# Last two experts' rows added on TensorE, the other 30 sums read back apart, and a final norm with ScalarE squares

## The diff under test

The last two experts' rows are no longer scattered to memory. Each is split into a high and a low part and multiplied on TensorE with a one-hot matrix from slots to tokens (`spots`), which puts their sum for 128 tokens into PSUM. The sums of the first 30 experts are read back from `acc_dram` once those have landed, and VectorE adds both and takes the row total with the same instruction. ScalarE takes the sum of squares about the mean in place of VectorE's statistics. The output rows of tiles 0 and 1 are filled with the norm's bias beforehand, and the scaled rows are added to them by a DMA with an add; tiles 2 and 3 get scale and bias on VectorE, and the last tile is stored in two halves from two queues. The last down products are ordered by halves of the columns.

```diff
+        sum_rows = gu_ring[:, 6:8, :].rearrange("p k (h n) -> p (k h) n", h=2)
+        final_rows = gu_ring[:, 4:6, :].rearrange("p k (h n) -> p (k h) n", h=2)
+        last_sums = (ps_gu[:, 2:4], ps_t[:], ps_y[:], ps_gu[:, 0:2])
...
 # SyncE
+            sp.dma_start(out[0, 0:FILLED * P, :], ln_b[0, 1].partition_broadcast(FILLED * P)).then_inc(out_filled, 16)
             sp.wait_ge(split_used, nth(E, (DN, KD // 2 - 2)) + 1)
             sp.dma_start(gain2, ln_g[0, 1].partition_broadcast(P)).then_inc(wide2_landed, 16)
             sp.dma_start(bias2, ln_b[0, 1].partition_broadcast(P)).then_inc(wide2_landed, 16)
...
-            sp.wait_ge(rows_added, 16 * E)
+            sp.wait_ge(low_ready, nth(E - 1, (GU, KD - 1)) + 1)
+            sp.wait_ge(rows_added, 16 * (E - 2))
             for t in range(NT):
-                sp.dma_start(xin[:, t, :], acc_dram[t * P:(t + 1) * P, :]).then_inc(sums_landed[t], 16)
-            for t in (*range(NT - 2), NT - 1, NT - 2):
-                sp.wait_ge(last_ready[t], 1)
-                sp.dma_start(out[0, t * P:(t + 1) * P, :], h1[:, t, :]).then_inc(out_stored, 16)
-            sp.wait_ge(out_stored, 16 * NT)
+                sp.dma_start(sum_rows[:, t, :], acc_dram[t * P:(t + 1) * P, :]).then_inc(sums_landed[t], 16)
+            for t in range(FILLED, NT - 1):
+                sp.wait_ge(last_ready, t - FILLED + 1)
+                sp.dma_start(out[0, t * P:(t + 1) * P, :], final_rows[:, t, :]).then_inc(out_stored, 16)
+            sp.wait_ge(last_ready, NT - FILLED + 1)
+            sp.dma_start(out[0, (NT - 1) * P:, BANK:], final_rows[:, NT - 1, BANK:]).then_inc(out_stored, 16)
...
 # ScalarE
-            weigh(slot[0:S, E - 1, 1:2], ps_gu[0:S, 0:2, :]).then_inc(y_ready, 1)
+            act.wait_ge(split_used, nth(E, (DN, 1)) + 1)
+            for n in range(2):
+                act.wait_ge(half_done, n + 1)
+                nc.scalar.activation(y_high[1][:, n, :], ps_gu[0:S, n, :], ACT.Copy, scale=slot[0:S, E - 1, 1:2])\
+                    .then_inc(y_high_ready, 1)
...
             for t in range(NT):
+                act.wait_ge(last_mean, t + 1)
+                nc.scalar.activation(last_sums[t], sum_rows[:, t, :].rearrange("p (b n) -> p b n", b=2), ACT.Square,
+                                     bias=neg_mean[:, t:t + 1], accum_out=squares[:, t:t + 1]).then_inc(last_squared, 1)
+                if t % 2 == 1:
+                    act.wait_ge(last_var, t // 2 + 1)
+                    nc.scalar.activation(std[:, t - 1:t + 1], var[:, t - 1:t + 1], ACT.Sqrt).then_inc(last_std, 1)
+                    act.wait_ge(last_rstd, t // 2 + 1)
+                    act.wait_ge(last_centred, t + 1)
+                    for u in (t - 1, t):
+                        if u < FILLED:
+                            nc.scalar.activation(final_rows[:, u, :], final_rows[:, u, :], ACT.Copy,
+                                                 scale=rstd[:, u:u + 1]).then_inc(last_scaled, 1)
+            act.wait_ge(last_ready, NT - FILLED)
+            act.dma_start(out[0, (NT - 1) * P:, 0:BANK], final_rows[:, NT - 1, 0:BANK]).then_inc(out_stored, 16)
...
 # GpSimd
-            for e in (E - 2, E - 1):
-                add_rows(e, e + 1, (e + 1) * 16)
...
-            pool.wait_ge(wide2_landed, 32)
-            for t in range(NT - 1):
+            pool.wait_ge(out_filled, 16)
+            for t in range(FILLED):
                 pool.wait_ge(last_scaled, t + 1)
-                nc.gpsimd.tensor_tensor(h1[:, t, :], h1[:, t, :], bias2, ALU.add).then_inc(last_ready[t], 1)
+                nc.gpsimd.dma_start(out[0, t * P:(t + 1) * P, :], final_rows[:, t, :], accum_op=ALU.add)\
+                    .then_inc(out_added, 16)
...
 # VectorE
+            def add_last(t):
+                dve.wait_ge(sums_landed[t], 16)
+                dve.wait_ge(last_spread, t + 1)
+                nc.vector.scalar_tensor_tensor(out=sum_rows[:, t, :], in0=sum_rows[:, t, :], scalar=1.0,
+                                               in1=last_sums[t].rearrange("p b n -> p (b n)"), op0=ALU.mult, op1=ALU.add,
+                                               accum_out=total[:, t:t + 1]).then_inc(last_summed, 1)
+                dve.wait_ge(last_summed, t + 1)
+                nc.vector.tensor_scalar(neg_mean[:, t:t + 1], total[:, t:t + 1], -1.0 / D, None, ALU.mult)\
+                    .then_inc(last_mean, 1)
...
             for t in range(0, NT, 2):
-                for u in (t, t + 1):
-                    dve.wait_ge(sums_landed[u], 16)
-                    moments(u, xin[:, u, :], last_step, last_stats)
-                nc.vector.tensor_scalar(var[:, t:t + 2], mv[:, t:t + 2, 1], LN_EPS, None, ALU.add).then_inc(last_var, 1)
+                add_last(t)
+                add_last(t + 1)
                 if t == 0:
                     dve.wait_ge(wide2_landed, 32)
-                centre(t, xin[:, t, :], gain2).then_inc(last_centred, 1)
-                dve.wait_ge(last_std, t // 2 + 1)
-                inverse_root(t, last_rstd, 2)
-                centre(t + 1, xin[:, t + 1, :], gain2).then_inc(last_centred, 1)
+                centre_last(t)
+                variances(t)
+                centre_last(t + 1)
+                inverse_roots(t)
             dve.wait_ge(last_centred, NT)
-            spread(NT - 1, bias2).then_inc(last_ready[NT - 1], 1)
+            dve.wait_ge(last_rstd, NT // 2)
...
+            for t in range(FILLED, NT - 1):
+                spread_last(t, slice(0, D))
+            spread_last(NT - 1, slice(0, BANK))
+            spread_last(NT - 1, slice(BANK, D))
...
 # TensorE
+            def spread_rows(t, n, b):
+                spot = spots[n][:, t * P:(t + 1) * P]
+                nc.tensor.matmul(last_sums[t][:, b, :], spot, y_high[n][:, b, :], start=(n == 0), stop=False)
+                return nc.tensor.matmul(last_sums[t][:, b, :], spot, y_low[n][:, b, :], start=False, stop=(n == 1))
+            pe.wait_ge(spots_ready, 2)
+            pe.wait_ge(y30_low_ready, 2)
+            for t in range(NT):
+                if t == NT - 1:
+                    pe.wait_ge(y_low_ready, 2)
+                for b in range(2):
+                    spread_rows(t, 0, b)
+                for b in range(2):
+                    pe.wait_ge(y_low_ready, b + 1)
+                    last = spread_rows(t, 1, b)
+                last.then_inc(last_spread, 1)
```

More of the change, by code:

```diff
@@ L56 @@
 WARM = 12
+FILLED = 2
 PARTS = 3
@@ L97 @@
 C_ALL = C_UP + 1
+C_ROW = C_ALL
+C_WITH_ROW = C_ROW + SEQ
 M_OWN = 0
@@ L106, in shape_constants @@
 def shape_constants():
-    c, m = np.zeros((P, C_ALL), np.float32), np.zeros((P, M_ALL), np.float32)
+    c, m = np.zeros((P, C_WITH_ROW), np.float32), np.zeros((P, M_ALL), np.float32)
     i = np.arange(P)
@@ L116, in shape_constants @@
     c[:, C_UP] = i % 4 >= 2
+    c[:, C_ROW:C_ROW + SEQ] = np.arange(SEQ) - ABSENT
     for g, win in enumerate(WINDOWS):
@@ L173, in trunk @@
         xg = sb("xg", [S, D])
+        token_row = sb("token_row", [S, SEQ])
+        total = sb("total", [P, NT])
+        neg_mean = sb("neg_mean", [P, NT])
+        squares = sb("squares", [P, NT])
         over_seq = sb("over_seq", [1, 2, NX], I32)
@@ L229, in trunk @@
         ident = cst[:, C_ID:C_ID + P]
+        sum_rows = gu_ring[:, 6:8, :].rearrange("p k (h n) -> p (k h) n", h=2)
+        final_rows = gu_ring[:, 4:6, :].rearrange("p k (h n) -> p (k h) n", h=2)
+        spots = [ht_high[0:S].rearrange("p k n -> p (k n)")[:, n * SEQ:(n + 1) * SEQ] for n in range(2)]
+        y_high = [ht_low[0:S].rearrange("p k n -> p (k n)").rearrange("p (b n) -> p b n", b=2),
+                  high[0:S, 0, 0:D].rearrange("p (b n) -> p b n", b=2)]
+        y_low = [low[0:S, 0, n * D:(n + 1) * D].rearrange("p (b n) -> p b n", b=2) for n in range(2)]
         ps_gu = ctx.enter_context(nc.psum_tensor("ps_gu", [P, 4, BANK], F32))
@@ L337, in trunk @@
         wide2_landed = sem("wide2_landed")
+        token_row_landed = sem("token_row_landed")
+        out_filled = sem("out_filled")
+        spots_ready = sem("spots_ready")
+        half_done = sem("half_done")
+        y30_high_ready = sem("y30_high_ready")
+        y30_low_ready = sem("y30_low_ready")
+        y_high_ready = sem("y_high_ready")
+        y_low_ready = sem("y_low_ready")
+        last_spread = sem("last_spread")
         sums_landed = [sem(f"sums_landed{t}") for t in range(NT)]
+        last_summed = sem("last_summed")
+        last_mean = sem("last_mean")
+        last_squared = sem("last_squared")
         table_loaded = sem("table_loaded")
-        last_step = sem("last_step")
-        last_stats = sem("last_stats")
         last_var = sem("last_var")
         last_std = sem("last_std")
+        last_step = sem("last_step")
         last_rstd = sem("last_rstd")
-        last_square = sem("last_square")
         last_centred = sem("last_centred")
         last_scaled = sem("last_scaled")
-        last_ready = [sem(f"last_ready{t}") for t in range(NT)]
```

(118 more changed lines are left out.)

## What the kernel has to compute

```python
def _layer_norm(x, g, b):
    mu = xf.mean(-1, keepdims=True)
    var = jnp.mean(jnp.square(xf - mu), -1, keepdims=True)
    return (xf - mu) * lax.rsqrt(var + LN_EPS) * g + b

# h: (1, 512, 1024) after the pooling layer's own norm
logits = xt @ router_w.T + router_b
top_v, top_e = lax.top_k(logits, 4)
gates = jax.nn.softmax(top_v, axis=-1)
# for each expert e and each of its tokens:
gu = xb @ wgu[e] + bgu[e]
hdn = (clip(gu[:, 1024:], -7, 7) + 1) * gate * sigmoid(1.702 * gate)   # gate = min(gu[:, :1024], 7)
y_e = (hdn @ wd[e] + bd[e]) * row_gate
# sum of a token's four y_e, then
h = _layer_norm(DEEPNORM_ALPHA * h + y, ln_g[i, 1], ln_b[i, 1])
```

## The kernel as it stood

| what | value |
|---|---|
| median of 3 runs | 1253.08 us (1251.27 to 1253.19) |
| the profiled execution's own time | 1251.08 us |
| span of the profiled execution | 1249.3 us |
| TensorE matmul busy | 1196.1 us (96%) |
| VectorE busy | 1087.0 us (87%) |
| ScalarE busy | 865.7 us (69%) |
| GpSimd busy | 216.2 us (17%) |
| memory traffic over the span | 348 GB/s |
| share of the chain that ended last | PE 95%, DVE 3%, DMA 1% |

### Its profile

The page is one execution under the profiler, slowest core; times in us unless marked ns, Lnnn a source line. Parts: engine busy times, 40 slices in busy tenths (PEclk is TensorE's granted clock), DMA queues, the critical chain, the costliest instruction groups (busy, mean ns, idle before and its releaser), DMA issues.

```text
span 1249.3 us, 18144 instructions
## 1 busy us (share of the span) xinstructions
PE 1196.1 (96%) x5678; PEld 968.9 (78%) x5679; DVE 1087.0 (87%) x819; ACT 865.7 (69%) x544; POOL 216.2 (17%) x112
## 2 busy tenths in 40 slices
PE   9979999999999999999999999999999999999970
PEld 6847888888888888888888888888888888888860
DVE  3767999999999999999999999999999999999965
ACT  3226777777777777777777777777777777777751
POOL 0100012122110222122211122222211122222112
PEclk8759999999999999999999999999999999999995
DMA  9757999999999999999999999999999999999813
GB/s 343 289 193 260 364 376 361 363 380 385 379 328 390 402 369 390 382 371 361 394 384 371 369 379 327 373 346 370 348 403 361 388 401 373 391 396 378 309 46 142
DMA packets 87946, 435.30 MB, mean 348 GB/s; under 512 B 13023, under 2 KB 14943, under 8 KB 55158
## 3 DMA queue, kind: packets, MB, share of 16 engines
q1 hardware_dynamic: 76208, 413.82, 86.3%
q0 software_dynamic: 8896, 17.02, 6.0%
q10 hardware_dynamic: 2822, 4.23, 1.0%
HBM read 419.56 MB, written 15.81 MB: 348 GB/s over the span
## 4 chain that ended last, share of the span: by engine, by line
PE 95%; DVE 3%; DMA 1%; ACT 0%; issue 0%; SPq 0%; POOLq 0%; ACTq 0%
PE ps_gu L388 20%; PE ps_gu L389 19%; PE ps_gu L391 19%; PE ps_y L406 9%; PE ps_y L412 9%; PE ps_y L408 9%; PE ps_t L365 3%; PE ps_gu L1368 1%; PE ps_gu L1251 1%; PE ps_gu L373 1%; DMA acc_rows<-y,sidx 1%; PE ps_y L1264 1%; PE ps_t L1313 1%; DVE stats L918 1%; DVE h L944 1%; PE ps_y L1313 0%
## 5 line engine op out<-in xcount | busy, mean ns | idle before, releaser
L979 DVE TENSOR_TENSOR low<-gu_ring,high 128x2048 fp32r<-128x2048 f32 x260 | 592.2, 2287 | 64.6 <-ACT high L584 64.4
L584 ACT ACTIVATE high<-gu_ring 128x2048 fp32r<-128x2048 f32 x260 | 498.7, 1919 | 162.4 <-PE ps_gu L391 133.3
L388 PE MATMUL ps_gu<-high,xt_high 128*128 128x512 f32 x1024 | 410.7, 401 | 2.6 <-DVE xt_low L1096 2.6
L389 PE MATMUL ps_gu<-low,xt_high 128*128 128x512 f32 x1024 | 401.8, 392 | 0.0
L979 DVE TENSOR_TENSOR low<-wd_ring,high 128x2048 fp32r<-128x2048 f32 x124 | 283.8, 2289 | 35.4 <-ACT high L584 35.4
L584 ACT ACTIVATE high<-wd_ring 128x2048 fp32r<-128x2048 f32 x124 | 237.7, 1917 | 74.8 <-PE ps_gu L391 74.8
L391 PE MATMUL ps_gu<-high,xt_low 128*128 128x512 f32 x1024 | 274.5, 390 | 0.0
L388 PEld LDWEIGHTS ps_gu<-high,xt_high 128*128 128x128 f32 x1024 | 193.5, 189 | 48.1 <-issue 6.8
L391 PEld LDWEIGHTS ps_gu<-high,xt_low 128*128 128x128 f32 x1024 | 192.6, 188 | 40.7
L389 PEld LDWEIGHTS ps_gu<-low,xt_high 128*128 128x128 f32 x1024 | 193.8, 189 | 37.7
L763 POOL DMA_INDIRECT xg<-h_rows,gidx x32 | 57.9, 1810 | 848.1 <-issue 848.1
(11 more groups left out here) (148 smaller groups left out, 596.1 us busy)
## 6 DMA issues: line engine op xcount, KB each, us to landing
gu_ring<-in_moe_wgu SPq DMA_DIRECT2D x256, 1024.0 KB, 7.9
wd_ring<-in_moe_wd SPq DMA_DIRECT2D x124, 1024.0 KB, 7.4
gu_ring<-in_moe_wd SPq DMA_DIRECT2D x4, 1024.0 KB, 8.9
acc_rows<-h ACTq DMA_DIRECT2D x5, 512.0 KB, 5.5
xin<-in_x SPq DMA_DIRECT2D x4, 512.0 KB, 11.8
h_rows<-h SPq DMA_DIRECT2D x4, 512.0 KB, 4.2
gu_bias<-gu_bias_parts SPq DMA_DIRECT2D x128, 3.0 KB
xin<-acc_rows SPq DMA_DIRECT2D x4, 512.0 KB, 4.8
```

Of the source, the lines that this page charges most:

```text
L388: nc.tensor.matmul(ps_gu[0:MC, n, :], xt_high[:, k, :], high[:, s, cols], start=False, stop=False)
L389: nc.tensor.matmul(ps_gu[0:MC, n, :], xt_high[:, k, :], low[:, s, cols], start=False, stop=False)
L584: nc.scalar.activation(high[:, ring_slot(e, unit), :], raw(e, unit), ACT.Copy).then_inc(high_ready, 1)
L979: nc.vector.tensor_tensor(low[:, s, :], raw(e, unit), high[:, s, :].bitcast(F32), ALU.subtract)\
```

## A guess before measuring

TensorE bounds the kernel until about 1211.1 us, then a serial tail: norm from about 1216.2 to 1233.1, last store 3.7, span 1236.8. Adding 3.8 gives 1240.6, rounded to 1241 us, range 1236 to 1247.

## Timing with the edit

Run time went down by 0.93%.

The changed kernel took 1240.36 us (median of 5 runs, 1238.39 to 1244.24) against 1253.08 us before: a ratio of 0.9907, with a 95% interval of 0.9894 to 0.992, or 12.7 us less. The forecast was 1241 us with a range of 1236 to 1247. The profiled execution took 1240.23 us, with a span of 1238.4 us; the profiled execution of before was 2.0 us faster than its own median, this one sits on it.

A forecast was written before the change was run, and what follows sets the result against it.

The forecast's parts named there:

- The old tail is serial and the change takes the scatter and the read back out of it: Behind the last expert product: a serial tail of 38 us, with scatter-add 9.80 us and read back 3.18 us.
- The sums queue behind gain and bias and the first tile lands 5.1 us after the last product, which starts the norm: Loads on one queue: bias lands at 1214.8, the sums' first tile at about 1216.2, starting the norm 10.4 us earlier.
- The products hide behind VectorE: TensorE's products for the last two experts, 7.4 us: first tile ready near 1213.7, each further tile (1.8 us) hidden.
- The norm takes 16.9 us: VectorE's ten passes 13.0 us, small operations 3.0, waits for ScalarE's squares about 0.9; the norm ends near 1233.1.
- The last store takes 3.7 us: End of the span: the last store, halved over two queues, takes about 3.7 us against 4.5 before; span 1236.8.
- The accumulating stores: Two stores starting near 1225 and 1226, at the scatter's 9.8 us, end at about 1236, just hidden.
- the other side: Accumulating stores at twice 9.80 us, one after the other: span 1265, time about 1269 us; chance of slower 0.02.
- The last product still ends at 1211.1 us, and span to time adds 3.8 us: TensorE's last expert product ends at about 1211.1 us; 3.8 us from span 1236.8 to time give 1240.6.

## Review

### Why the prediction was right, and where its steps were off

The main cause of the 12.7 us is that the last experts' rows no longer pass through memory before the norm. Before, 15.5 us lay between the last down product and the norm's first instruction, 9.8 of them a scatter-add and 3.2 a read back; after, 6.1 us. That is 9.4 of the 12.9 us by which the tail shrank (the time from the last down product to the end of the span); the norm itself gave 2.5 and the stores 1.1. Put alone, the new norm took 1250.9 us against 1251.7 for the kernel before, and the new way of the rows took 1247.98. Their tails are 2.9 and 5.9 us shorter than before, 8.8 together, where the change as a whole has 12.9. Most of the 4.1 us that only the pair gives lies in the norm: with the new rows and the old norm the four adds are passes of their own, 4.9 us, and the norm grows from 18.2 to 21.7 us; in the changed kernel VectorE takes the row totals with the very instruction that adds the products, ScalarE takes the squares, and the norm shrinks to 15.7.

- **The old tail is serial and the change takes the scatter and the read back out of it.** Right. With the scatter and the read back put in place of the products and the norm as changed, the norm again started 15.4 us behind the last product.
- **The sums queue behind gain and bias and the first tile lands 5.1 us after the last product, which starts the norm.** Right in what it named as the last wait, off in its size: 6.1 us. The step that missed is the moment of issue. The prediction had the loads of the sums issued directly behind that of the bias (in the trace of after that would be at about 1211.3); they were issued at 1216.05, since SyncE's queue issued nothing for 3.8 us between its branch and the loads. With the loads put ahead of the branch they were issued at 1211.45, and the first tile still took 6.99 us to land: the transfers of gain and bias ahead hide all but 0.9 us of the pause. Only with the loads issued ahead of gain and bias, in the last expert (1185.3), did the norm start 2.4 us behind the last product, and the time fell to 1237.29 us.
- **The products hide behind VectorE.** That TensorE's products of the last rows cost nothing was right while the sums land late. The first tile's sums of the last rows were ready at 1215.4, 3.8 us before they were used. With the sums there early, VectorE waits for the products of the first two tiles, 0.90 and 0.43 us.
- **The norm takes 16.9 us.** It took 15.7: VectorE's ten passes, with the reading of the totals, are 12.9 us (forecast 13.0), the wait for the squares 0.6 (0.9), and the small operations cost 2.2 us of the norm's time where 3.0 were forecast, for some of them lie under the start of a long pass.
- **The last store takes 3.7 us.** It took 3.4. The accumulating stores were done by 1235.2, ahead of the end, as forecast (whether they slow the last stores beside them was not tried); the other side, in which each takes twice a scatter's 9.8 us and they run one after the other, did not come: the slower took 7.2 us and they overlapped.
- **The last product still ends at 1211.1 us, and span to time adds 3.8 us.** Both were wrong. The 3.8 us set the median of the kernel before against the span of a profiled execution that was itself 2.0 us faster than that median. The true difference was 1.8 us in both kernels (1251.08 to 1249.3, 1240.23 to 1238.4). The last down product ended 2.0 us later in the profiled execution of after than in that of before. That the two misses of 2.0 us cancel is luck, and without it the forecast would have been 2 us off. Counted from the last down product the forecast was 25.7 us of tail (1236.8 less 1211.1), and 25.3 were measured; here too a start of the norm that came 1.0 us late is made up for by a norm 1.2 us shorter and a store 0.3 us shorter.

What stays open is 1 to 2 us ahead of the tail. Against 19 runs of the kernel before with a median of 1251.7 us, the kernels with the sums loaded in the last expert, with them just ahead of the branch, with the new norm alone and with the new way of the rows alone were faster by 14.4, 10.6, 0.8 and 3.7 us, where their tails are shorter by 15.8, 12.0, 2.9 and 5.9. So 1.4 to 2.2 us were lost ahead of the tail. The traces show where 1.1 of them lie. VectorE splits the same two weight tiles at the ends of this stretch, first in the kernel before, then in the changed one (start us, us, engine line op out<-in):

```profile
142.48 2.29 DVE L979 TENSOR_TENSOR low<-wd_ring,high 128x2048 fp32r<-128x2048 f32 x1 [0.42 <-ACT high L584]
...
1199.77 2.29 DVE L979 TENSOR_TENSOR low<-gu_ring,high 128x2048 fp32r<-128x2048 f32 x1
```

```profile
143.33 2.29 DVE L1034 TENSOR_TENSOR low<-wd_ring,high 128x2048 fp32r<-128x2048 f32 x1 [0.42 <-ACT high L632]
...
1201.73 2.29 DVE L1034 TENSOR_TENSOR low<-gu_ring,high 128x2048 fp32r<-128x2048 f32 x1
```

Between them lie 1057.29 us before and 1058.40 after, and 1058.37 to 1058.39 in the four kernels of the experiments. So the walk through the experts became 1.1 us longer in every kernel that was built from the changed one, though the diff shows no change of an expert's own work there; why is not shown, and of the kernel before there is only one trace. The rest falls into the first 143 us, where these five traces are 0.7 to 4.3 us later than that of before.

### What to carry to other kernels

When the last step of a loop goes through memory only to be added to something, compute that last step's share on chip and read the rest back early: it takes the round trip off the end. Such a read-back is worth as much as its place in the queue. Here, behind a branch and 1 MB of loads that are needed later, it gave away about 3 us that came back when it was issued 31 us earlier; that place is open only if nothing is added to the sums afterwards. And an added pass takes back part of the gain (here 3.5 of 9.2 us) unless it does other work in the same instruction; measure both halves of such a change, alone and together. For the forecast, set a profiled span against the time of the same execution, not against the median.

### What the runs showed of the hardware

SyncE's queue issued nothing for 3.81 us between a branch that isn't entered and the first instruction behind its body. With the new way of the rows alone it was 3.94 us at the same place. With the loads in front of the branch the chain had no such pause. What SyncE does in that time was not tried; from 1209 to 1222 us the trace of after also has five transfers on queues that the profile calls instruction (1 and 4 packets), and whether SyncE waits for one of them is not shown.

Two operations of VectorE were drawn out beside GpSimd's adds in the old norm. In the timeline of the kernel before, a pass of VectorE over 128x1024 takes 1.28 us, but two operations end with the GpSimd add beside them or need longer than it:

```profile
1233.35 4.65 POOL L864 TENSOR_TENSOR h<-h,pw 128x1024 f32<-128x1024 f32 x2 [17.97 <-ACT h L751]
...
1234.74 1.29 DVE L918 BATCH_NORM_STATS2 stats<-xin 128x6 f32<-128x512 f32 x2
...
1236.31 1.72 DVE L1213 TENSOR_SCALAR var<-mv 128x2 f32<-128x2 f32 x1
...
1241.39 2.34 POOL L864 TENSOR_TENSOR h<-h,pw 128x1024 f32<-128x1024 f32 x1 [3.40 <-ACT h L751]
1241.43 3.38 DVE L949 SCALAR_TENSOR_TENSOR h<-h,rstd,pw 128x1024 f32<-128x1024 f32 x1
```

An operation on two values per partition took 1.72 us, where its like at 1229.73 took 0.17, and ended when GpSimd's add did (1238.0). The last pass took 3.38 us: it had begun 0.04 us behind GpSimd's add, which ended at 1243.73, and needed 1.1 us more. That is 1.6 and 2.1 us of the old norm, 3.7 together, and more than the 2.5 us by which the norm became shorter. Not every operation suffers: the statistics at 1234.74 ran beside GpSimd's adds too and took their usual 1.29 us. After the change, where GpSimd only issues transfers, no VectorE operation of the norm is drawn out:

```profile
1230.03 0.17 DVE L1304 TENSOR_SCALAR var<-squares 128x2 f32<-128x2 f32 x1 [0.63 <-ACT ps_gu L796]
...
1232.36 2.61 DVE L1335 SCALAR_TENSOR_TENSOR gu_ring<-gu_ring,rstd,pw 128x1024 f32<-128x1024 f32 x3
```

With the old norm and GpSimd's adds back, behind the new way of the rows, the last pass took 3.38 us again, while the small operation happened to meet no add and took 0.17. This fits the Trainium skill, "SBUF — State Buffer", section "SBUF: two separate sides", by which VectorE and GpSimd share a pair of ports under an exclusive lock, which VectorE needs for an operation in a two-port mode or, against a GpSimd operation that reads SBUF, for one with two inputs from SBUF, and the later one waits for the whole instruction of the other. The last pass, which reads rows and bias from SBUF, agrees with it (3.38 against 1.28 us), and so do the statistics with their one input (1.29 us); the lock itself no trace here shows.

An accumulating store of 512 KB from GpSimd's queue took about 1 us to issue (0.96 and 1.17) and 6.1 us to land in the median, 7.2 the slower of the two (7.5, 9.1 and 8.1 in the three experiments that keep these stores), less than the 9.8 us that the chain gives to a scatter-add of at most 96 rows with its issue.
